# Dense layers in plain float32 with column-grouped matmuls, and all remaining weight splits on VectorE

### Which function is being tuned?

```python
proj = rms_norm(x) @ w_in                    # q, k, v, u; 1024 -> 2048
att  = diff_attention(q, k, v)               # 4 heads
ssm  = s5_scan(u); y = gelu(ssm); y = rms_norm(y * sigmoid(y @ w_glu))
x    = x + rms_norm(concat([att, y]) @ w_out)
mk, mv = rms_norm(mem) @ w_mk, rms_norm(mem) @ w_mv
q    = rms_norm(x) @ w_mq
x    = x + rms_norm(softmax(q @ mk.T / 16) @ mv @ w_mo)
h    = rms_norm(x)
x    = x + rms_norm((silu(h @ w_gate) * (h @ w_up)) @ w_down)   # 2816 wide
```

### What does the change do?

Only the weights ahead of the scans' end (u, k, q, v, mk, mv: 16 units) are still split, and all of their low parts are made by VectorE. out, mq, mo, gate, up and down are multiplied as plain float32 straight from the ring. Their matmuls take 64 prompt rows as one operand in two column halves (output partitions 0 to 63 and 64 to 127) and the 4 decode rows, padded to 32, in four column groups. Token tiles are laid out to match, 128 partitions by 512 + 256; sums of squares are joined across partitions by a small matmul. The FFN goes in 6 blocks of 512 columns (the last of 256). The slots of the high parts and two more join the weight ring, their opening moves earlier, and the memory caches are loaded earlier. glu and the inner products of the attentions are computed as before.

```diff
+BLOCKS = 6
+LAST = BLOCKS - 1
+
...
-def low_on_vector(kind, i):
-
-    if kind in EARLY:
-        return kind == "u"
-    if kind in ("out", "mq", "mo"):
-        return i % 2 == 1
-    return kind != "down" and (kind, i) != ("up", 1)
-
...
+SPLIT = [n for n, u in enumerate(UNITS) if u[0] in EARLY]
+LO_DVE, LO_POOL = SPLIT, []
...
-    MIX_AT, FFN_AT = [ROT + 8192, V0, U4, UT], [MEM, MEM + 8192, X_LO, X_LO + 8192]
-    RING_AT = [RAW + 8192 * i for i in range(RING)] + MIX_AT + FFN_AT
...
+    DENSE_AT = [HI + 8192 * hi_place[n] for n in SPLIT[-HI_N:]]
+    RING_AT = [RAW + 8192 * i for i in range(RING)] + MIX_AT + DENSE_AT + FFN_AT
...
-    FFN_AFTER = (("om_full", 2), ("mem_stored", 32))
+    DENSE_AFTER = [(("mv_full", 2 * i + 2),) for i in range(1, 4)]
+    FFN_AFTER = [(("mv_full", 8),)] * 2 + [(("om_full", 2), ("mem_stored", 32))] * 2 + [(("om_full", 2),)] * 2
...
+        return n >= (UNIT["mo", 0] if r < RING + 4 + len(DENSE_AT) else FFN)
...
-        for n in range(UNIT["mq", 0], UNIT["mo", 0]):
+            e.dma_start(g_rows[:, i, :], A["gains"][:, i, :]).then_inc(S("g_in"), 16)
+        for n in range(UNIT["mq", 0], UNIT["mq", 2]):
             load_unit(n)
-
-        e.wait_ge(S("mv_full"), 8)
+        e.wait_ge(S("o_full"), 1)
         e.dma_start(mkT_s[:], A["mem_k_cache"]).then_inc(S("cache_in"), 16)
         e.dma_start(mv_s[:], A["mem_v_cache"]).then_inc(S("cache_in"), 16)
-        for n in range(UNIT["mo", 0], FFN):
+        for n in range(UNIT["mq", 2], FFN):
...
+        low("k", 0)
+        low("k", 1)
...
+        low("q", 0)
+        low("q", 1)
...
+        low("v", 0)
...
+        low("v", 1)
         scan(0)
         scan(1)
         memory_norm()
+        low("mk", 0)
...
+        low("mk", 1)
         scan(3)
-
...
+        low("mk", 3)
...
+        low("mv", 0)
...
+        low("mv", 1)
...
+            e.wait_ge(S("n_root"), i + 2)
+            e.reciprocal(col(C_RS + 2 * i, 2), col(C_HB + 2 + 2 * i, 2)).then_inc(S("n_rstd"), 1)
...
+        def main_in(b, ch, x, w, ks, start):
+
+            for j, k in enumerate(ks):
+                for a in range(2):
+                    out = bank(b)[64 * a:64 * a + 64, :].rearrange("p (g c n) -> p g c n", g=2, c=2)[:, :, ch, :]
+                    ins = mm(out, x[:, k, 0:OWN], w[:, j * 512 + 256 * a:j * 512 + 256 * a + 256].rearrange("p (g n) -> p g n", g=2), start=start and j == 0, stop=False,
+                             skip_group_check=True)
+            return ins
+
+        def dec_in(b, ch, x, w, ks, start):
+
+            for j, k in enumerate(ks):
+                for g in range(4):
+                    ins = mm(bank(b)[32 * g:32 * g + 32, ch * P:(ch + 1) * P], x[:, k, S0:T], w[:, j * 512 + g * P:j * 512 + (g + 1) * P], start=start and j == 0,
+                             stop=False, skip_group_check=True)
+            return ins
+
+        def raw(kind, i):
+
+            n = UNIT[kind, i]
+            e.wait_ge(*loaded(n))
+            return ring[place[n]]
...
-        def dense(kind, b, x_h, x_l):
...
-                for k in range(KT):
-                    if kind == "mq" and i == 0 and k % 4 == 0:
-                        e.wait_ge(S("x2_lo"), k // 4 + 1)
-                    ins = tokens_in(bank(b + i // 2)[0:T, cols], slice(k * 256, (k + 1) * 256), x_h[:, k, :], x_l[:, k, :], k == 0, k == KT - 1, w)
-                ins.then_inc(S(kind + "_full"), 1)
...
+                w = raw(kind, i)
+                kh, ch = i // 2, i % 2
+                if i % 2 == 0:
+                    e.wait_ge(*ready[kh])
+                main_in(b, ch, x, w, K_HALF[kh], i == 0)
+                if i == 0:
+                    e.wait_ge(*ready[2])
+                dec_in(b + 1, ch, x, w, K_HALF[kh], i == 0).then_inc(S(kind + "_full"), 1)
+                if i == 1 and sums_of is not None:
+                    norm_sums(sums_of)
...
+        def gate_or_up(kind, b, bk, full):
+            if b >= 2 and kind == "gate":
+                e.wait_ge(S("h"), b - 1)
+            for kh, i in enumerate(block_units(b)):
+                w = raw(kind, i)
+                if b == 0 and kind == "gate":
+                    e.wait_ge(S("x2"), 4 + kh)
+                ks, width = (K_HALF[kh], 512) if b < LAST else (range(KT), 256)
+                half, quarter, groups = width // 2, P, width // P
+                for j, k in enumerate(ks):
+                    for a in range(2):
+                        mm(bank(bk)[64 * a:64 * a + 64, 0:half], x2[:, k, 0:OWN], w[:, j * width + half * a:j * width + half * a + half],
+                           start=kh == 0 and j == 0, stop=False, skip_group_check=True)
+                if b == 0 and kind == "gate" and kh == 0:
+                    e.wait_ge(S("x2"), 6)
+                for j, k in enumerate(ks):
+                    for g in range(groups):
+                        ins = mm(bank(bk)[32 * g:32 * g + 32, 256:384], x2[:, k, S0:T], w[:, j * width + g * P:j * width + (g + 1) * P], start=False, stop=False,
+                                 skip_group_check=True)
+                ins.then_inc(S(full), 1)
...
-            for half in range(2):
-                for k in range(2):
-                    cols = slice(k * D + half * 512, k * D + (half + 1) * 512)
-                    ins = tokens_in(bank(half)[0:T, :], cols, hT_hi[:, p % 2, k, :], hT_lo[:, p % 2, k, :], p == 0 and k == 0,
-                                    p == PAIRS - 1 and k == 1, w)
+        def down(b):
...
+                w = raw("down", i)
+                for j in range(2):
+                    for a in range(2):
+                        mm(bank(0)[64 * a:64 * a + 64, :], hT[:, b % 2, 2 * half + j, 0:OWN], w[:, j * D + 512 * a:j * D + 512 * a + 512], start=i == 0 and j == 0,
+                           stop=False, skip_group_check=True)
+                for j in range(2):
+                    for g in range(4):
+                        ins = mm(bank(1)[32 * g:32 * g + 32, 0:256], hT[:, b % 2, 2 * half + j, S0:T], w[:, j * D + 256 * g:j * D + 256 * g + 256], start=i == 0 and j == 0,
+                                 stop=False, skip_group_check=True)
                 ins.then_inc(S("d_full"), 1)
```

More of the change, by code:

```diff
@@ L46 @@
 DFF = 2816
-PAIRS = DFF // 256
 EPS = 1e-6
@@ L93, in matrices @@
     sel[:64, 0] = sel[64:, 1] = 1.0
-    return np.eye(P, dtype=np.float32), stack, sel
+    rows = np.arange(P)
+    same = [(rows[:, None] % n == rows[None, :] % n).astype(np.float32) for n in (64, 32)]
+    return np.eye(P, dtype=np.float32), stack, sel, np.concatenate(same, 1)
 def shape_tables(core):
@@ L333, in load_unit @@
             elif place[n] >= RING:
-                for name, value in FFN_AFTER if n >= FFN else MIX_AFTER[place[n] - RING]:
+                for name, value in free_when(n, place[n]):
                     e.wait_ge(S(name), value)
@@ L636, in root_table @@
[L636 to L667, removed]
+        high_until(UNIT["mv", 3])
+        def squares(main, dec, i):
+            for a, (src, part) in enumerate(((main, MAIN), (dec, DEC))):
+                e.activation(junk[:, part], src, ACT.Square, scale=D ** -0.5, accum_out=col(C_SS + 2 * i + a)).then_inc(S("n_ss"), 1)
+        def root(i, src):
+            e.activation(col(C_HB + 2 * i, 2).unsqueeze(2), src, ACT.Sqrt, bias=col(C_EPS)).then_inc(S("n_root"), 1)
@@ L677, in _ @@
-        e.wait_ge(S("mv_out"), 8)
-        e.dma_start(O["mem_v"], mv_tok[0:MEM_OWN, 0, :]).then_inc(S("mem_stored"), 16)
+        norm_root(1)
+        load_table(ACT.Exp)
         e.wait_ge(S("n_rstd"), 2)
         e.wait_ge(S("k_stored"), 16)
-        for a in range(2):
-            e.wait_ge(S("mq_full"), 2 * a + 2)
-            e.activation(q_sb[:, 512 * a:512 * a + 512], bank(6 + a)[0:T, :], ACT.Copy, scale=col(C_RS + 1, rows=T)).then_inc(S("qm_out"), 1)
+        e.wait_ge(S("mq_full"), 4)
@@ L729, in _ @@
[L729 to L733, removed]
-            high_until(UNIT["down", p])
-        h_high(PAIRS - 1)
-        root_table()
-        for a in range(2):
-            e.wait_ge(S("d_full"), 2 * (PAIRS - 1) + a + 1)
-            squares(bank(a)[0:T, :], 4, a)
-        root(4)
+        mv_out(3, (1,))
+        e.wait_ge(S("mv_out"), 8)
+        e.dma_start(O["mem_v"], mv_tok[0:MEM_OWN, 0, :]).then_inc(S("mem_stored"), 16)
@@ new lines, in gate, with h_out @@
+        def gate(b):
+            e.wait_ge(S("g_full"), block_units(b)[-1] + 1)
+            if b == 0:
+                e.wait_ge(S("n_rstd"), 4)
+            if b >= 2:
+                e.wait_ge(S("h"), b - 1)
+            for c, (part, rows) in enumerate(h_parts(b)):
+                e.activation(sil[rows, b % 2, part], bank(2 + 2 * (b % 2))[rows, part], ACT.Silu, scale=col(C_RS + 6 + c)[rows]).then_inc(S("sil"), 1)
+        def h_out(b):
+            e.wait_ge(S("hT_full"), b + 1)
+            if b >= 2:
+                e.wait_ge(S("d_full"), 2 * (b - 1))
+            n = 2 if b < LAST else 1
```

(188 more changed lines are left out.)

378 lines of the change are left out of this document (157 added, 221 removed).

### Where does the old version spend its time?

How to read it: one execution, slowest core, us unless ns; L and a number is a source line. 1 busy time by engine, 2 the same in 40 slices (tenths; PEclk the granted TensorE clock), 3 DMA queues, 4 the chain that set the end, 5 groups by cost and what they waited for, 6 DMA issues and landing times.

```text
span 438.2 us, 7093 instructions; the slowest of 8 cores (428.8 to 438.2 us)
## 1 busy us (share of the span) xinstructions
PE 357.2 (81%) x2983; PEld 327.0 (75%) x2983; DVE 324.8 (74%) x462; ACT 204.1 (47%) x276; POOL 184.0 (42%) x51
## 2 busy tenths in 40 slices
PE   7598609699879586996999928959987899999982
PEld 6597609699769475896699928848987687888771
DVE  1678999999999997594155798075286989999912
ACT  2567300354320265812375633272469276567632
POOL 3065920404942040760074690044009746664580
PEclk9699956999998899696999986997999899999998
DMA  7971500557020015350588600960899799999600
GB/s 194 315 238 72 191 0 5 108 197 270 1 96 1 0 27 163 129 205 1 195 288 178 261 0 24 325 265 1 278 316 365 279 327 323 345 343 343 251 0 25
DMA packets 16023, 76.09 MB, mean 174 GB/s; under 512 B 3708, under 2 KB 6140, under 8 KB 7672
## 3 DMA queue, kind: packets, MB, share of 16 engines
q1 hardware_dynamic: 13680, 74.02, 50.2%
q0 software_dynamic: 320, 1.05, 0.7%
q10 hardware_dynamic: 1992, 0.57, 0.7%
HBM read 73.73 MB, written 0.85 MB: 170 GB/s over the span
## 4 chain that ended last, share of the span: by engine, by line
DVE 45%; PE 24%; ACT 9%; DMA 9%; issue 5%; POOL 4%; SPq 1%; POOLq 1%; ACTq 0%; DVEq 0%
DMA ring<-in_w_units 9%; DVE W L786 7%; ACT w_hi L417 6%; PE pall L1228 5%; PE pall L1230 5%; PE pall L1229 5%; DVE ring_lo L315 4%; POOL ring_lo L315 4%; DVE sp L786 4%; DVE c_out L1042 3%; DVE sc L792 3%; DVE b_pad L941 2%; DVE W L981 2%; DVE sc L789 2%; DVE zg L786 2%
## 5 line engine op out<-in xcount | busy, mean ns | idle before, releaser
L315 POOL TENSOR_TENSOR ring_lo<-ring,w_hi 128x2048 fp32r<-128x2048 f32 x32 | 163.8, 5128 | 214.3 <-ACT w_hi L417 214.2
L417 ACT ACTIVATE w_hi<-ring 128x2048 fp32r<-128x2048 f32 x61 | 114.6, 1909 | 18.1 <-DMA ring<-in_w_units 16.4
L315 DVE TENSOR_TENSOR ring_lo<-ring,w_hi 128x2048 fp32r<-128x2048 f32 x29 | 102.7, 3540 | 26.4 <-ACT w_hi L417 26.4
L1228 PE MATMUL pall<-w_hi,x_hi 128*68 128x256 f32 (+2 forms) x304 | 86.4, 284 | 1.2 <-POOL ring_lo L315 1.2
L1230 PE MATMUL pall<-w_hi,x_lo 128*68 128x256 f32 (+2 forms) x304 | 85.5, 281 | 0.0
L1229 PE MATMUL pall<-ring_lo,x_hi 128*68 128x256 f32 (+2 forms) x304 | 85.3, 281 | 0.0
L1228 PEld LDWEIGHTS pall<-w_hi,x_hi 128*68 128x68 f32 (+2 forms) x304 | 44.8, 147 | 3.2 <-POOL ring_lo L315 1.6
L1229 PEld LDWEIGHTS pall<-ring_lo,x_hi 128*68 128x68 f32 (+2 forms) x304 | 44.5, 147 | 1.6 <-issue 0.2
L1230 PEld LDWEIGHTS pall<-w_hi,x_lo 128*68 128x68 f32 (+2 forms) x304 | 44.4, 146 | 0.5
L1241 PE MATMUL pall<-x_hi,w_hi 128*128 128x256 f32 (+1 forms) x128 | 28.1, 304 | 7.0 <-DVE ring_lo L315 5.0
L1241 PEld LDWEIGHTS pall<-x_hi,w_hi 128*128 128x128 f32 x128 | 21.9, 209 | 7.6 <-DVE ring_lo L315 5.2
(11 more groups left out here) (294 smaller groups left out, 763.7 us busy)
## 6 DMA issues: line engine op xcount, KB each, us to landing
ring<-in_w_units SPq DMA_DIRECT2D x62, 1024.0 KB, 9.2
xn<-in_x_win SPq DMA_DIRECT2D x4, 516.0 KB, 11.8
u<-uT SPq DMA_DIRECT2D x16, 64.5 KB, 2.1
mn<-in_mem_win SPq DMA_DIRECT2D x1, 1024.0 KB, 6.2
mkT_s<-in_mem_k_cache SPq DMA_DIRECT2D x1, 1024.0 KB, 6.5
mv_s<-in_mem_v_cache SPq DMA_DIRECT2D x1, 1024.0 KB, 10.7
consts<-in_consts SPq DMA_DIRECT2D x1, 640.0 KB, 13.6
y_tok<-in_x_own SPq DMA_DIRECT2D x1, 272.0 KB
```

The source lines that it names most:

```text
L315: e.tensor_tensor(ring_lo[r][:], ring[r][:], high(n)[:].bitcast(F32), ALU.subtract).then_inc(S(name), 1)
L417: e.activation(high(u)[:], ring[place[u]][:], ACT.Copy).then_inc(S("w_hi_ready"), 1)
L1228: mm(out, x_h, wh[:, cols], start=first, stop=False)
```

### What were the times without the change?

| stretch of the slowest core, us | PE busy | DVE busy | ACT busy | POOL busy | DMA |
|---|---|---|---|---|---|
| whole, 438.2 | 357.2 | 324.8 | 204.1 | 184.0 | 76.09 MB |
| 40 to 60 | 11.27 | 19.14 | 7.09 | 16.69 | 106 GB/s |
| 100 to 120 | 17.48 | 19.86 | 8.58 | 13.81 | 124 GB/s |
| 180 to 200 | 17.09 | 19.77 | 5.83 | 11.69 | 113 GB/s |
| 280 to 300 | 14.21 | 10.89 | 12.31 | 9.29 | 218 GB/s |
| 360 to 380 | 19.13 | 19.13 | 14.04 | 11.32 | 333 GB/s |

### Did it help?

Faster: a run takes 6.1% less time than it did.

The changed kernel takes 410.98 us (median of three executions: 409.21, 410.98, 411.93) against 437.24 us before, a ratio of 0.9386 with a 95% interval of 0.9352 to 0.942: 26 us less.

A forecast was written before the change was run, and what follows sets the result against it. The prediction took the scans, with VectorE busy 150 of 160 us, and the dense layers behind them to 427 us as what matters: 437 - 5 - 20 - 8, with a few us for a shorter tail, gave 402 us, range 380 to 422.

The forecast's parts named there:

- The scans: Stretch up to 200 us: 32 us of added VectorE splits against 35 to 40 us of stalls given back; 5 us gained.
- its way to a slower kernel: Non-overlapping quarter-width matmuls in the FFN, plus late k, q, v splits holding up scans by 10 us: 440 us; slower 0.04.
- The stretch from the output projection to the FFN: Between scans and FFN: 16.6 us wait for weights and split waits go, norms stay serial; 20 us of 85 off.
- The pace of the dense matmuls: Dense layers: a 1 MB unit as plain float32 in column groups costs 2.6 to 3.2 us on TensorE.
- The way it could have gone wrong: Dense layers: quarter-width matmuls bound by weight loads do not overlap; FFN at 3.8 us a unit, 125 us.
- The FFN: Gate, up and down layers: 33 units at 2.9 us, about 95 us against 103; 8 us off.
- the ring: FFN start: some ten units can already lie in the larger weight ring, which helps while the pace hardly changes.
- the tail: End of the kernel: a shorter tail, worth a few us in the sum.

### Why was the prediction right, and where its steps were not?

The forecast was 402 us with a range of 380 to 422, faster with a chance of 0.94. The kernel took 411 us. Direction and range held; three of the steps behind them did not, and their errors partly cancelled.

**The main cause.** What the change gained came first of all from taking the low splits of the dense weights away, GpSimd's above all. The kernel before with only those low parts left out, and its three-pass matmuls, loads and layouts kept, took 418.29 us against 438.05: 19.8 of the 26 us. With none left out but all of the dense ones made by VectorE in place of GpSimd it took 429.04 against 445.04 us on its chip: 16 us. A split takes GpSimd 5.13 us and VectorE 2.29 us, and VectorE stalls beside it: in the norm behind the output projection two multiplies took 8.94 us beside GpSimd's splits, 4.54 us beside one, 1.03 us beside none. VectorE's own splits were held as well: 19 of them in the FFN took 3.99 us each beside GpSimd's, and 31 took 2.29 us each with GpSimd idle. The Trainium skill, page "SBUF — State Buffer", section "Who interferes with whom", says that a VectorE instruction with two SBUF inputs contends with a GpSimd instruction that reads SBUF, for ports that only one of them holds at a time; z and g_rows both lie in SBUF, and the trace agrees: a VectorE operation on one column took 3.35 us in place of 0.15 and ended within 0.01 us of GpSimd's split. How the 16 us divide between this hold and the plain slowness of GpSimd's splits was not separated.

**The clock behind the norm.** The hold had a second price that the prediction did not name. TensorE waited 8.54 us for the norm, its granted clock fell to 0.50, the 1.2 GHz level, and from the first turn of tokens to the mq layer it needed 6.40 us. Without the dense low parts the wait was 0.96 us, the clock stayed at 1.00, and nearly the same matmuls needed 3.89 us.

**The scans: 5 us forecast, none came.** The prediction set 32 us of new splits against 35 to 40 us of stalls given back. The balance of busy time came out better than that: VectorE is busy 129.05 us in place of 149.56 between 40 and 200 us. But the step took a shorter busy time for a shorter stage. A split is a link in a circle: ScalarE needs a free slot for the high part, TensorE frees it after its matmuls, and these need VectorE's low part. GpSimd ran that circle beside VectorE's own work. In VectorE's one queue it made VectorE wait 24.0 us for high parts, and the stage ended at 202.48 us, where it had ended at 200.92. The prediction had this wait, late k, q and v splits, only in its way to a slower kernel. With these splits put back on GpSimd the changed kernel took 407.87 us. Whether another place of the low parts in VectorE's order would have kept the 20 us was not tried.

**The stretch from the output projection to the FFN: 20 us forecast, 25.1 measured, for partly other reasons.** The prediction named a wait for weights of 16.6 us on the chain and the waits for splits, and left the norms as they were. The low splits account for 13.2 us, and the norm is the largest part of them: its stretch went from 29.7 to 21.8 us with only the low parts gone. The other 11.9 us are read from the traces by comparing the changed kernel with the old one without low parts; no run takes these apart. The memory output's way to mo takes 8.7 us in place of 13.5. Some 2 us of that are clock: the granted clock was 0.77 in the old stretch, and the same matmuls at 1.00 needed 11.3 us in the run with VectorE's low parts; the rest fits the new layout, computed in column groups with tokens as rows. The stretch up to the first turn of tokens, with its norm, is 3.0 us shorter. One half of an mv product (3.0 us), which stood between that turn and mq, now fills the softmax's time, and turn to mq is 2.9 us shorter; scores to the softmax's turn is 2.7 us shorter all the same, as ScalarE no longer makes high parts ahead of the exponentials. The mq layer and the last norm are together 1.5 us longer. The transfer on the chain was a poor guide: it stood there with 15.46 us also in the run without low parts, which had gained 13.2 us in this stretch, and with five slots fewer, opened later, the changed kernel took 412.67 us, and TensorE waited 2.0 us for weights.

**The pace of the dense matmuls: right.** A unit was put at 2.6 to 3.2 us from the starts of the grouped attention scores; it takes 2.89 us (1.88 for the prompt rows, 1.01 for the decode rows), against 2.83 us for three passes. The way it could have gone wrong, matmuls that do not overlap, would have cost much: with one column group after the other the kernel takes 490.57 us. The Trainium skill, page "TensorEngine Tiling (Array Packing)", section "Theoretical Speedup", puts tiling at up to 2 times the speed for a dimension of up to 64 and up to 4 times for one of up to 32. Here neighbours in one group instead of alternating groups cost 1.48 and 2.4 times (and nothing in the down layer), so the trace shows a gain within these bounds, but not the full factor.

**The FFN: 95 us forecast, 100.6 measured.** The step multiplied 33 units by 2.9 us. It left out the last block, whose gate and up units take 1.90 + 1.87 = 3.77 us each, and six turns of h at about 0.5 us: 31 x 2.89 + 2 x 3.77 + 3 = 100 us. TensorE is busy 99.78 of 100.50 us there, at full granted clock, so it alone sets the FFN. Before, the FFN took 105.4 us and not the 103 us that the prediction counted from. The gain (4.8 us, where 8 were forecast) is not one of the ring, as the prediction had it. It is what is left of the 7.5 us for which TensorE waited on low parts before (5.5 us on GpSimd's splits, 2.0 us on VectorE's low parts of h), after 2.0 us more of matmuls (99.8 us busy against 97.8) and 0.7 us of waits; the old passes without the low parts need 97.4 us. Together with a tail of 5.9 us in place of 7.7 us the part from the FFN on gave 6.6 us.

**The sum.** In the profiled spans: 438.2 + 0.9 (up to out) - 25.1 - 4.8 (FFN) - 1.8 (tail) = 407.4 us. Against the steps of the forecast the scans came out 5.9 us worse, the FFN 3.2 us worse and the stretch between them 5.1 us better; the tail was right to 0.2 us, and the span before was 1.2 us above the 437 us of the sum. That the total came as near as it did is in part luck. The remaining 3.6 us to the measured 410.98 us are the 1.8 us between span and time of an execution, and the 1.8 us by which the profiled one was faster than the median.

### What carries over to other kernels?

Before crediting an arithmetic change, ask what it lets other engines stop doing: here TensorE's pace did not change (2.83 to 2.89 us a unit), and three quarters of the gain came from preparation work that vanished or, done by another engine, would have been cheap. Moving work off a slow helper onto the busy engine pays where nothing waits in a circle on it, as in the FFN, and brings nothing where the engine's queue then has to wait for its own consumers. Look also at what a stalled engine does to the next: a wait of TensorE can cost a second time through its clock. When matmuls use column groups, let neighbours in the queue lie in different groups, above all where several of one group would follow each other.

### What did the runs show of the hardware?

- Plain float32 with 64 rows in halves and 32 in quarters streams a 128 x 2048 unit in 2.89 us, where three passes of 68 rows need 2.83 us.
- Matmuls of one column group in a row are slower than alternating ones by 1.48 times for halves of 256 columns (2.79 against 1.88 us for 16 instructions) and 2.4 times for quarters of 128 (2.39 against 1.01 us for 32); the down layer's, twice as wide and two of a group in a row, took 1.88 + 1.02 us, against 1.87 + 1.00.
- Even a one-column VectorE operation took 3.35 us beside a GpSimd split, where the next one like it took 0.15 us. VectorE's own splits took 3.99 us on average beside GpSimd's in the FFN, and 2.29 us with GpSimd idle.
- After 8.54 us without a matmul TensorE's granted clock stood at 0.50, and three-pass matmuls of 256 columns started 0.213 us apart, not 0.118.
